# Routed rows: head 0's queries taken one token tile at a time, head 1's choice moved among the scored rows

### Which function is being tuned?

```python
def peer(h, w_q, sub_keys, u_tab, v_tab):      # h: 256 tokens x 2048, after rms_norm
    q = (h @ w_q).reshape(bsz, length, 8, 2, 64)          # 8 heads, two halves of 64
    s = jnp.einsum("blhsk,hsnk->blhsn", q, sub_keys)      # 128 keys per half
    s1, i1 = lax.top_k(s[..., 0, :], 16)
    s2, i2 = lax.top_k(s[..., 1, :], 16)
    cand_s = s1[..., :, None] + s2[..., None, :]          # 16 x 16 candidates per head
    cand_i = i1[..., :, None] * 128 + i2[..., None, :]
    top_s, pos = lax.top_k(cand_s, 16)
    idx = jnp.take_along_axis(cand_i, pos, axis=-1)       # 8 x 16 = 128 rows per token
    g = jax.nn.softmax(top_s, axis=-1)
    u = jnp.take(u_tab, idx, axis=0)                      # rows of 2048 float32
    act = jax.nn.gelu(jnp.einsum("td,tkd->tk", x, u))
    v = jnp.take(v_tab, idx, axis=0)
    return jnp.einsum("tk,tkd->td", g * act, v)

h = h + peer(rms_norm(h), ...)
return rms_norm(h, final_g)
```

### What was edited?

Head 0's queries are made for one tile of tokens and then for the other, with the last four blocks of 128 columns turned and scaled per tile. VectorE chooses head 0's rows for tile 0 in the first four steps, makes the last block of `hn` after them, and takes the choice of head 1 in steps behind the first scored rows of tile 0, ahead of the choice of the next two heads. GpSimd's first gather no longer waits for the last load of query weights to land. The load of the keys moves to SyncE, into the phase before.

```diff
 def sp_memory(c):
...
                 loaded.after(("ffn_g", "in")), 16)
+            c.nc.sync.dma_start(c.experts.keys, c.I["keysT"]).then_inc(loaded.after(("keys", "in")), 16)
...
+    def rows_turned(self, q, t):
+
+        if q < KD // 4 - 1:
+            return turn_free(("ffn_x", q), 4, NT)
+        return [("free", ("last_rows", t, pair)) for pair in range(2)]
+
+    def queries_out(self, h, t):
+
+        return ("free", ("query", h) if h else ("query", 0, t))
...
+FIRST_CHOICE = 4
+CHOICE_STEPS = 8
...
-    yield from c.pe.wait_ge(("keys", "in"), *[("free", ("query", h)) for h in range(h0, h0 + n) if h < HH or h % HH == 0])
+    yield from c.pe.wait_ge(("keys", "in"), *[X.queries_out(h, t) for h in range(h0, h0 + n) if h < HH or h % HH == 0])
...
+def pe_last_rows(c, X, t):
+
+    L = c.memory.L
+    yield from c.pe.wait_ge(("free", (L.name, L.blocks[-1][0], t)))
+    for pair in range(2):
+        key = ("last_rows", t, pair)
+        bank = yield from pe_bank(c, c.aux, key)
+        for a in range(2):
+            k = KD - 4 + 2 * pair + a
+            mm = c.nc.tensor.transpose(bank[:, a * P:(a + 1) * P], X.H[:, t, k * P:(k + 1) * P], c.ident[:, :])
+        mm.then_inc(c.pe_full.after(("full", key)), 1)
+
+
+def v_last_rows(c, X, t):
+
+    key = ("last_rows", t, 0)
+    yield from c.v.wait_ge(("full", key))
+    for a in range(2):
+        k = KD - 4 + a
+        ins = c.nc.vector.tensor_scalar(X.cols(k)[:, t * P:(t + 1) * P], c.bank[key][:, a * P:(a + 1) * P], c.col("ffn_g", k),
+                                        None, ALU.mult)
+    ins.then_inc(c.v_out.after(("free", key)), 1)
+
+
+def a_last_rows(c, X, t):
...
+def pe_first_queries(c, X, t, at={}):
+
+    pe, L, key = c.pe, X.q_lins[0], ("query", 0, t)
+    bank = yield from pe_bank(c, c.lin, key)
+    for k in range(L.K):
+        load = (L.name, L.n0, k - k % L.kc)
+        if k in at:
+            yield from at[k]
+        yield from pe.wait_ge(("in", load), *X.rows_turned(k // 4, t))
+        mm = c.nc.tensor.matmul(bank[:, 0:P], c.slot(load, L.kc, HH * P)[:, k % L.kc, 0:P], X.cols(k)[:, t * P:(t + 1) * P],
+                                start=(k == 0), stop=(k == L.K - 1), skip_group_check=True)
+    mm.then_inc(c.pe_full.after(("full", key)), 1)
...
 def pe_experts(c):
     nc, pe, X = c.nc, c.pe, c.experts
-    last_rows = pe_ffn_rows(c)(KD // 4 - 1)
-    for h in range(HH):
-        yield from pe_queries(c, X, h, 1, None if h else last_rows)
+    yield from pe_first_queries(c, X, 0, {4: pe_last_rows(c, X, 0)})
+    yield from pe_last_rows(c, X, 1)
+    yield from pe_choose(c, X, 0, 0, 1)
+    yield from pe_first_queries(c, X, 1)
+    for h in range(1, HH):
+        yield from pe_queries(c, X, h, 1)
         yield from pe_choose(c, X, 0, h, 1)
...
 def v_experts(c):
     nc, v, X, step = c.nc, c.v, c.experts, c.v_step
     vt = nc.vector.tensor_tensor
-    yield from v_ffn_rows(c, KD // 4 - 1)
-    yield from v_ffn_gained(c, KD // 4 - 1)
+    yield from v_last_rows(c, X, 0)
     yield from v_rms(c, "ffn_x", ("y_mem", "squares"))
     nc.vector.tensor_copy(X.rs, c.st[:, 0:NT]).then_inc(step.after(("ffn_x", "scale")), 1)
-    for h in range(HH):
-        if h == 0:
-            yield from v_copy_out(c, ("query", h), X.qT[:, h, :], lambda: c.bank[("query", h)][:, 0:SEQ])
-        v.side = [v_choose(c, X, 0, h, 1)]
-        yield from v.aside(0)
+    yield from v_copy_out(c, ("query", 0, 0), X.qT[:, 0, 0:P], lambda: c.bank[("query", 0, 0)][:, 0:P])
+    yield from v_last_rows(c, X, 1)
+    v.side = [v_choose(c, X, 0, 0, 1)]
+    yield from v.aside(FIRST_CHOICE)
+    yield from v_ffn_gained(c, KD // 4 - 1)
+    v.side += [v_choose(c, X, 0, h, 1) for h in range(1, HH)]
+    yield from v.wait_ge(("ffn_gained", KD // 4 - 1, NT - 1))
     for n, (t, table, k) in enumerate(ORDER):
...
             choice = choice_at(t, k)
-            if choice is not None:
-                if choice[2] == 0:
-                    v.side = [v_choose(c, X, choice[0], choice[1] * HH)]
+            if choice is not None and choice[2] == 0:
+                v.side.append(v_choose(c, X, choice[0], choice[1] * HH))
+            if choice is not None or (t == 0 and k < CHOICE_STEPS):
                 yield from v.aside(1)
...
 def a_experts(c):
     nc, a, X = c.nc, c.a, c.experts
-    loaded = Signal(c, "keys_in", 16)
-    nc.scalar.dma_start(X.keys, c.I["keysT"]).then_inc(loaded.after(("keys", "in")), 16)
-    yield from a_ffn_rows(c, KD // 4 - 1)
+    yield from a_last_rows(c, X, 0)
     yield from a_rstd(c, "ffn_x", st_tmp(c, NT))
-    yield from a.wait_ge(("ffn_gained", KD // 4 - 1, NT - 1), ("ffn_x", "scale"))
+    yield from a_last_rows(c, X, 1)
+    yield from a.wait_ge(("ffn_gained", 0, NT - 1))
+    yield from a_copy_out(c, ("query", 0, 1), X.qT[:, 0, P:SEQ], lambda: c.bank[("query", 0, 1)][:, 0:P])
     for h in range(1, HH):
         yield from a_copy_out(c, ("query", h), X.qT[:, h, :], lambda: c.bank[("query", h)][:, 0:SEQ])
+    yield from a.wait_ge(("ffn_gained", KD // 4 - 1, NT - 1), ("ffn_x", "scale"))
     for h in range(HH):
         yield from a_choose(c, X, 0, h, 1)
     for h in range(HH, E_HEADS, HH):
...
-    yield from g.wait_ge(("used", last_load(c.memory.L)), ("used", ("parts", c.memory.L.name)),
-                         ("in", last_load(X.q_lins[-1])))
+    yield from g.wait_ge(("used", last_load(c.memory.L)), ("used", ("parts", c.memory.L.name)))
+    while last_load(X.q_lins[-1]) not in c.unit_of:
+        c.stuck["g"] = last_load(X.q_lins[-1])
+        yield None
```

More of the change, by code:

```diff
@@ L3439, in parts_turned @@
     def parts_turned(self, ch):
-        return [key for q in (ch // 4, ch // 4 + 1) for key in turn_free(("ffn_x", q), 4, NT)]
+        return [key for q in (ch // 4, ch // 4 + 1) for t in range(NT) for key in self.rows_turned(q, t)]
+    def rows_turned(self, q, t):
[4 more added lines that the diff above has]
+        return ("free", ("query", h) if h else ("query", 0, t))
 LAG = 2 * TOPK
@@ L3532, in pe_choose, with pe_queries @@
         mm.then_inc(c.pe_full.after(("full", key)), 1)
-def pe_queries(c, X, h0, n, beside=None):
+def pe_last_rows(c, X, t):
[17 more added lines that the diff above has]
+def a_last_rows(c, X, t):
+    key = ("last_rows", t, 1)
+    yield from c.a.wait_ge(("full", key))
+    for a in range(2):
+        k = KD - 2 + a
+        ins = c.nc.scalar.activation(X.cols(k)[:, t * P:(t + 1) * P], c.bank[key][:, a * P:(a + 1) * P], ACT.Identity,
+                                     scale=c.col("ffn_g", k))
+    ins.then_inc(c.a_out.after(("free", key)), 1)
+def pe_first_queries(c, X, t, at={}):
[9 more added lines that the diff above has]
+    mm.then_inc(c.pe_full.after(("full", key)), 1)
+def pe_queries(c, X, h0, n):
     pe, L = c.pe, X.q_lins[h0 // HH]
@@ L3540, in pe_queries @@
         load = (L.name, L.n0, ch)
-        if ch == L.chunks[-1] and beside is not None:
-            yield from beside
         yield from pe.wait_ge(("in", load), *X.parts_turned(ch))
```

### What does the profiler show before the change?

How to read it: one execution, slowest core, us unless ns; L and a number is a source line. 1 busy time by engine, 2 the same in 40 slices (tenths; PEclk the granted TensorE clock), 3 DMA queues, 4 the chain that set the end, 5 groups by cost and what they waited for, 6 DMA issues and landing times.

```text
span 3138.7 us, 35467 instructions
## 1 busy us (share of the span) xinstructions
PE 2807.4 (89%) x12740; PEld 1970.6 (63%) x12740; DVE 2269.4 (72%) x3782; ACT 1041.9 (33%) x2129; POOL 1161.0 (37%) x1973
## 2 busy tenths in 40 slices
PE   6999999889999999999999899993788888787887
PEld 4677888556688888787876778882333333333333
DVE  5558888775767776555785565569978778788768
ACT  5454345224355554444432554420000010100101
POOL 6677887860000000000121000017655565555653
PEclk9999999999999999999999999996899999998999
DMA  9977586543647775555454454469999999999997
GB/s 380 388 279 264 208 277 202 231 172 135 203 130 250 252 236 188 188 188 206 155 191 134 161 204 146 173 211 420 417 418 417 418 412 414 402 418 411 415 417 294
DMA packets 297872, 865.10 MB, mean 276 GB/s; under 512 B 30249, under 2 KB 154537, under 8 KB 228009
## 3 DMA queue, kind: packets, MB, share of 16 engines
q1 hardware_dynamic: 216448, 417.56, 38.4%
q0 software_dynamic: 77024, 434.65, 34.0%
q10 hardware_dynamic: 4224, 10.62, 0.9%
HBM read 965.94 MB, written 17.96 MB: 313 GB/s over the span
## 4 chain that ended last, share of the span: by engine, by line
PE 62%; DVE 20%; DMA 11%; ACT 3%; issue 3%; POOL 1%; SPq 0%; ACTq 0%; DVEq 0%; POOLq 0%
PE lin L569 13%; PE lin L3579 8%; PE lin L494 7%; PE lin L496 6%; PE lin L495 6%; PE lin L571 6%; DVE arena L3779 5%; DMA ring<-in_peer_v,arena 4%; PE lin L395 4%; DMA ring<-in_peer_u,arena 2%; DMA arena<-in_peer_v,arena 2%; DVE weight_parts L452 2%; DVE scratch L916 1%; DVE aux L3726 1%; DMA arena<-in_peer_u,arena 1%
## 5 line engine op out<-in xcount | busy, mean ns | idle before, releaser
L452 DVE TENSOR_TENSOR weight_parts<-ring,weight_parts 128x512 fp32r<-128x512 f32 (+2 forms) x994 | 671.8, 689 | 466.3 <-ACT weight_parts L440 461.8
L440 ACT CAST weight_parts<-ring 128x512 fp32r<-128x512 f32 (+2 forms) x994 | 593.3, 607 | 696.6 <-PE lin L496 359.6
L569 PE MATMUL lin<-parts,weight_parts 128*128 128x512 f32 x1792 | 640.4, 401 | 12.7 <-DVE weight_parts L452 9.9
L3579 PE MATMUL lin<-ring,scratch 128*128 128x512 f32 x1112 | 521.8, 623 | 96.7 <-ACT scratch L3837 52.3
L571 PE MATMUL lin<-parts,weight_parts 128*128 128x256 f32 x1792 | 501.3, 280 | 0.0
L3579 PEld LDWEIGHTS lin<-ring,scratch 128*128 128x128 f32 x1112 | 216.2, 199 | 397.7 <-issue 339.4
L494 PE MATMUL lin<-weight_parts,parts 128*128 128x512 f32 (+2 forms) x1092 | 419.0, 384 | 24.6 <-DVE weight_parts L452 17.2
L3779 DVE CUSTOM_DVE_ANT_0 arena<-ring,aux 128x2048 f32<-128x2048 f32 x146 | 333.7, 2286 | 110.5 <-DMA ring<-in_peer_u,arena 103.8
L495 PE MATMUL lin<-weight_parts,parts 128*128 128x512 f32 (+2 forms) x1092 | 410.3, 376 | 0.0
L496 PE MATMUL lin<-weight_parts,parts 128*128 128x512 f32 (+2 forms) x1092 | 410.1, 376 | 0.0
L569 PEld LDWEIGHTS lin<-parts,weight_parts 128*128 128x128 f32 x1792 | 338.3, 189 | 110.4 <-DVE weight_parts L452 16.0
(11 more groups left out here) (357 smaller groups left out, 3788.7 us busy)
## 6 DMA issues: line engine op xcount, KB each, us to landing
ring<-in_ada_row_loads SPq DMA_DIRECT2D x64, 1024.0 KB, 7.9
ring<-in_w_in_fourier SPq DMA_DIRECT2D x64, 1024.0 KB, 8.5
ring<-in_ada_front_loads SPq DMA_DIRECT2D x32, 1024.0 KB, 9.8
ring<-in_w_in_attn SPq DMA_DIRECT2D x32, 1024.0 KB, 6.7
ring<-in_w_out_fourier SPq DMA_DIRECT2D x16, 2048.0 KB, 8.0
ring<-in_w_in SPq DMA_DIRECT2D x24, 1024.0 KB, 7.3
ring<-in_mem_k_loads SPq DMA_DIRECT2D x16, 1024.0 KB, 11.7
ring<-in_w_out_attn SPq DMA_DIRECT2D x8, 2048.0 KB, 8.0
```

Source lines behind the costliest of these rows:

```text
L440: c.nc.scalar.copy(c.w_parts[:, q, 0, 0:L.per * w], weights_of(c, L, load, w, k)).then_inc(c.a_high.after(("high", L.name, i)), 1)
L452: c.nc.vector.tensor_tensor(c.w_parts[:, q, 1, 0:L.per * w], weights_of(c, L, load, w, k), c.w_parts[:, q, 0, 0:L.per * w].bitcast(F32), A ...
L569: c.nc.tensor.matmul(pairs(banks[j][:, :]), c.w_parts[:, q, 0, b], x, start=(k == 0), stop=False, skip_group_check=True)
L3579: mm = nc.tensor.matmul(X.sums[t][b][:, :], c.diag[:, X.diag_of(t, k), :], X.buf_of[t, 1, k][:, b * 512:(b + 1) * 512], start=(k == PE_ROW ...
```

### How fast was the old version?

| | |
|---|---|
| measured time, median of 3 runs | 3136.74 us (3134.27 to 3139.26) |
| the profiled execution's span | 3138.7 us |
| busy share of the span | PE 89%, DVE 72%, ACT 33%, POOL 37% |
| mean DMA rate | 276 GB/s |
| queue of the gathers (software_dynamic) | 434.65 MB |
| DMA, tenths busy, in 40 slices of the span | `9977586543647775555454454469999999999997` |
| DMA GB/s in the last 14 slices | 211 420 417 418 417 418 412 414 402 418 411 415 417 294 |

### Did it help?

About level: a run takes 0.44% more time than it did.

The changed kernel takes 3151.73 us (median of 7 runs, 3149.03 to 3158.59) against 3139.26 us for the kernel before (7 runs, 3130.67 to 3143.84). The ratio is 1.0044, 95% interval 1.0032 to 1.0057. The medians differ by 12.5 us; the ratio, which goes over all the runs, makes it 14 us slower.

A forecast was written before the change was run, and what follows sets the result against it. The prediction took DMA to bound the kernel from the first scored rows on. Earlier gathers win 4 us, spent where DMA later runs dry, for a net some 8 us slower: 3145 us, range 3133 to 3153.

The forecast's parts named there:

- DMA sets the end: From the first scored rows on, DMA bounds the kernel at 424 GB/s, about 2.5 us per 1 MB gather.
- ScalarE and TensorE held back behind the choice: Query copy for heads 2 and 3 waits for head 1's exponential behind five scored rows; TensorE's last groups move 13 us later.
- The size: Whole kernel: net some 8 us slower, with the 4 us won spent while DMA runs dry; chance of slower 0.63.
- how much later the 18th gather is served: End of the gathers into weight buffers: the 18th gather served near 2158 us, against 2149 before.
- the exponential at 2124 us: Head 1's exponential on ScalarE, behind five rows of 2.29 us and the choices, near 2124 from a first row at 2101.5.
- TensorE's last groups: TensorE's last two query groups after ScalarE's copy: 27.9 us in the kernel before, predicted to move to about 2154 us.
- The gain of the earlier gathers: Start of the gathers: first gather near 2095 instead of 2102.62 us; of 7.5 us, 4 us of transfer time counted as won.

### Why the change is slower, and where the prediction fell short

**The main cause.** Spreading head 1's choice over the scored rows costs the time. The choice, about 10 us of VectorE, used to be done while the first gathered rows were on their way. The change leaves that wait empty (8.13 us of idle VectorE ahead of the first scored row) and puts the work among the first rows, 8 us of it in one step between the second row and the third. With it head 1's exponential on ScalarE comes late, and behind that a copy of queries, TensorE's last query groups and the buffers that these free for gathers 16 and 17 (counted from 0). DMA ran empty before gather 17: it moved nothing from 2160.5 to 2162.5 us. With the choice put back ahead of the rows and all else of the change kept, the kernel took 3136.78 us, ratio 0.9992 to the kernel before; with the spread alone in the kernel before it took 3155.17 us, ratio 1.0045, the same as the whole change with 1.0044. In the first 110 us of the routed part DMA moves 6.5 MB less, 15.7 us at the 415 GB/s at which both kernels run from there on.

**DMA sets the end: right, once the buffers are free.** The prediction held that from the first rows on the kernel is bound by the gathers, so that the end moves with what they lose at the start. The bytes account for the difference of the two profiled spans, 15.7 against 15.3 us. Between 2120 and 2163 us of the changed kernel, though, DMA was short of work again and again, and the prediction said this too.

**ScalarE and TensorE held back behind the choice: right.** The prediction said that ScalarE copies out the queries of heads 2 and 3 only behind head 1's exponential, that the exponential would move behind five scored rows, and that the last gathers into weight buffers would then wait. The trace shows it: TensorE idle for 18.65 us, gathers 16 and 17 held 5.48 and 5.86 us. With only the order on ScalarE changed, copy first, the stall was 0.68 us and the time 3142.41 us: 0.30% of the 0.44% came back, about 9 us.

**The size: the step that failed, 8 us forecast and 14 measured.** The mechanism held; the term that failed is how much later the 18th gather is served. The prediction put that at 9 us, 2158 against 2149 before, as TensorE's last groups would end at 2154. In the two profiles the first 19 MB of gathers were through at 2169.4 us against 2153.6 before, 15.8 us later (1.7 of them because the whole stage began later in that execution). From there to the end both kernels keep DMA full, so this lag is the loss. It came about so:
- It put the exponential at 2124 us; it came at 2129.3. Of these 5.3 us, 1.7 are a later start of the whole stage, and 2.3 more are the first row, which reached VectorE at 2105.5 and not at 2101.5. The rest, 1.3 us, lies between the first row and the exponential; there VectorE idled 1.71 us between the first two rows while ScalarE loaded a table (1.28 us) and took head 0's own exponential.
- It counted 28 us for TensorE's last groups. After the idle stretch they took 30.24 us: the granted clock was 0.50 (the level of 1.2 GHz) from 2120 to 2130 and 0.70 from 2130 to 2140. Without the stall they took 27.89 us. By both points they ended at 2161.5 and not at 2154.
- From TensorE's end to the 18th gather served it counted 4 us; it was 7.9, with gather 17 issued only at 2162.34. Against this, in the kernel before the 18th gather was served at 2153.6 us, 4.6 us later than the 2149 that it counted.

It also let the late rows act through the weight buffers alone. It left out that gathers 6 to 11 wait for rows 0 to 5, which the same choice spreads apart: gather 8 waited 9.24 us for row 2 and DMA fell to 0.45 busy in 2120 to 2130. That is a gap in the prediction but not what made its size wrong, since DMA had caught up with all that was issued and stood empty before gather 17. It shows when ScalarE's copy goes first: that kernel is still 0.14% above the kernel before, and by the two ratios 0.22% above the kernel with the choice up front.

The clock in the changed kernel (us, then PE, PEld, DVE, ACT, POOL, the granted clock PEclk, DMA share, GB/s):

```profile
2120.00:2130.00 10.00, 0.00 (x0) 0.00 (x0) 9.39 (x16) 0.69 (x2) 3.50 (x2) 0.50 0.45 159
2130.00:2140.00 10.00, 9.85 (x37) 8.23 (x38) 8.02 (x19) 0.74 (x3) 5.46 (x4) 0.70 0.68 231
2140.00:2150.00 10.00, 10.00 (x48) 8.79 (x47) 10.00 (x28) 0.59 (x1) 8.67 (x4) 1.00 0.96 329
```

The Trainium skill says the same of the two levels ("TensorE: Matmul & The Clock Gate", Part 1): throttled is the default, and activity releases the array to 2.4 GHz. The trace agrees, with 0.50 while TensorE stood idle and 1.00 in the row from 2140 on, when it was busy throughout.

**The gain of the earlier gathers: spent, as said, and smaller than counted.** The prediction took 4 us of transfer time as won by issuing the first gather earlier, and lost again in the stretch in which DMA runs dry. It was: by 2112 us the changed kernel had moved 1.9 MB more, and then DMA ran empty. With the choice up front the first gather is issued 7.2 us earlier than before, counted from the last add of the layer before, but the first row is scored only 2.6 us earlier. There the time to the end is 2.9 us shorter in one execution, and over all runs no gain is shown (ratio 0.9992, interval 0.9983 to 1.0001). Six buffers are free at first; once they are filled, the next gather waits for VectorE, so in these two kernels the lead is worth about what the first scored row gains, not what the first gather gains. Whether the wait for the last weights or the split by token tile brings the earlier gather was not tried apart, and neither were finer steps of the choice.

### What carries over to other kernels?

Work that an engine does while it waits for a transfer costs little; moved behind the transfer's first results it can land on the path, even where the later stretch is bound by DMA, since the first results release the buffers that keep DMA fed. Before interleaving a job, follow what its end releases on engines that run in order: here one exponential of 0.31 us held a copy, the copy held TensorE, and TensorE held the buffers. Look at the last point at which the bottleneck runs empty: what happened to it earlier is waited out there, so two hold-ups of one supply need not add up, and mending the later one uncovers the other. And price a first transfer that is issued earlier by how much sooner its buffer is used up.

### What did the runs show of the hardware?

The first 1 MB gather of the changed kernel took longer to arrive than the 2.5 us that a gather takes on average once DMA is full: issued at 2097.13 us, it let VectorE go at 2105.47, 8.3 us later, with five more gathers issued behind it and DMA 0.94 busy and more from 2096 us on, partly with the last weight load. The Trainium skill ("DMA: Bandwidth & Descriptors", Anatomy of one DMA) gives 2.0 us plus the bytes at 436 GB/s for one transfer from GpSimd's queue, by which an estimate for 1 MB is 4.4 us; the measured time beside other transfers is nearly twice that, and no run here had a gather by itself.

GpSimd's issue of a gather took 0.98 to 0.99 us in some stretches and up to 3 us in others. It goes with where the row that VectorE scores at the same time has its operands. In the two kernels, before and changed, 60 issues had the whole of their first 0.98 us beside one row scored from two operands in SBUF, and each of them took 1.90 to 3.05 us; 302 lay so beside one row whose second operand was in PSUM (`aux`), and each took 0.98 to 1.00 us. An example of the first from the changed kernel, GpSimd and VectorE:

```profile
2141.87 2.95 POOL L3959 DMA_INDIRECT ring<-in_peer_u,arena  x1 [0.30 <-issue]
...
2141.68 2.28 DVE L3843 CUSTOM_DVE_ANT_0 arena<-arena 128x2048 f32<-128x2048 f32 x1
```

An example of the second from the kernel before:

```profile
2239.80 0.99 POOL L3896 DMA_INDIRECT ring<-in_peer_v,arena  x1 [0.30 <-issue]
...
2238.92 2.29 DVE L3779 CUSTOM_DVE_ANT_0 arena<-ring,aux 128x2048 f32<-128x2048 f32 x1 [0.68 <-DMA ring<-in_peer_u,arena]
```

At nearly 3 us an issue, GpSimd is slower than the 2.5 us that DMA needs for 1 MB, so while such rows are scored it cannot build up a backlog: from 2140 to 2150 us the changed kernel, with issues of 2.95 and 2.68 us, moved 329 GB/s and not 415. The Trainium skill ("SBUF — State Buffer", Who interferes with whom) says that a VectorE instruction with two inputs in SBUF contends with a GpSimd instruction that reads SBUF; the rows agree, but no run took this cause away by itself, so it is read from the timeline and not shown.
